# Inverting 64x64 triangular blocks from 16x16 corners instead of 32x32 corners

## What was changed

The diagonal corners become 16x16: 15 columns instead of 31, twice as many corners for each tile, and one batch for each row block (5 on the slowest core, where there were 4). Two new steps stand between the load of the inverses and T2: TA and TB multiply, on TensorE, the 16x16 inverses with the 16x16 part of the matrix between them, and join two of them to a 32x32 inverse and, for what needs it, its transpose. Their result passes through ScalarE (TA) and VectorE (TB, which adds the diagonal part). The corners travel through DRAM in another layout: MS and LX move whole rows of 64 numbers, LB and SI rows of 16 numbers, and two zero fills are stored once per core. In the scheduler the costs and ranks of the steps are changed too, and the deep ring of masked matrices holds 5 full tiles instead of 10 halves.

```diff
     S = 32
-    NBLK = P // S
-    BATCHES = arm.batches
-    COLUMNS = S - 1
+    E = 16
+    NBLK = P // E
+    BATCHES = arm.blocks
+    COLUMNS = E - 1
     PAIRS = (COLUMNS + 1) // 2
     KEPT = 4
     SPARE = 3
-    KR, VR, ER, VS, ML, OS = 4, 2, 2, 4, 10, 3
+    KR, VR, ER, VS, ML, OS = 4, 2, 2, 4, 5, 3
...
+            add(("TA", c), ("LX", c), ("F1", c), c and ("TB", c - 1))
+            add(("TB", c), ("TA", c), c >= 2 and ("T5", c - 2), c - 2 in OUT_TILES and ("TO", c - 2))
+            add(("T2", c), ("TB", c), c and ("T3", c - 1))
             add(("T4", c), ("T1", c), c >= 2 and ("KS", 2 * c - 2))
...
+                add(("TO", c), ("T3", c), ("P", NBK - 1, NL - 1, last_share))
...
+        def squares_of(i, dram):
+
             c0, c1 = BATCHES[i]
-            return dram[c0:c1].rearrange("c h b j i -> (c h b) (j i)")
-
-        def corner(b, tile, slot):
-            return tile[b * S:(b + 1) * S, slot, :, b % 2 * S:(b % 2 + 1) * S]
+            return dram[c0:c1].rearrange("c h p (b x) -> (c h p b) x", x=E * (H + 1))[:, 0:E * H]\
+                .rearrange("n (r k) -> n r k", k=H)[:, :, 0:E]
+
+        def rows_of(c, p, dram):
+
+            return dram[c, :, p, 0:H * H].rearrange("h (r k) -> r h k", k=H)
...
-                    for b in range(NBLK):
-                        sp.dma_start(m_d[c, :, b].rearrange("h j i -> j h i"), corner(b, m_w, c % 2)).then_inc(m_out[c % 2], 16)
+                    for p in range(2):
+                        sp.dma_start(rows_of(c, p, m_d), m_w[half(p), c % 2]).then_inc(m_out[c % 2], 16)
...
+                        sp.wait_ge(mem_ok, 8)
+                        for dram in (t_d, tt_d):
+                            flat = dram.rearrange("c h p x -> c (h p x)").rearrange("c (a k) -> a c k", a=P)
+                            sp.dma_start(flat, x[:].rearrange("p s h k -> p (s h k)")[:, 0:flat.shape[2]].unsqueeze(1)
+                                         .to_broadcast([P, NT, flat.shape[2]])).then_inc(zeros_in, 16)
...
+                    sp.dma_start(blk[0:n].rearrange("n (r k) -> n r k", k=E), squares_of(i, m_d)).then_inc(blk_in[i], 16)
...
                 elif kind == "SI":
                     i, = a
                     sp.wait_ge(inv_ok[i], 1)
+                    if i == 0:
+                        sp.wait_ge(zeros_in, 32)
                     for dram, tile in ((t_d, inv), (tt_d, inv_t)):
-                        sp.dma_start(rows_of(i, dram), tile[0:blocks_in(i)]).then_inc(inv_out[i], 16)
+                        sp.dma_start(squares_of(i, dram), tile[0:blocks_in(i)].rearrange("n (r k) -> n r k", k=E))\
+                          .then_inc(inv_out[i], 16)
                 elif kind == "LC":
                     c, = a
                     src, dst = loads_of(c)
                 elif kind == "LX":
...
+                        sp.wait_ge(m_free, M_BEFORE["TB", c - 2] + 1)
+                    for dram, tile in ((t_d, xd), (tt_d, xd_t)):
+                        for p in range(2):
+                            sp.dma_start(tile[half(p), c % 2], rows_of(c, p, dram)).then_inc(xd_in[c % 2], 16)
...
-                    nc.gpsimd.tensor_copy(m_low[:, c % ML], m_w[:, c % 2, :, S:]).then_inc(m_ok, 1)
+                    if c == 0:
+                        pool.wait_ge(tables_in, TABLES)
+                    nc.gpsimd.tensor_tensor(m_low[:, c % ML], m_w[:, c % 2], heads(m_mask), ALU.mult).then_inc(m_ok, 1)
...
+                elif kind == "TA":
+                    c, = a
+                    act.wait_ge(ta_ps, c + 1)
+                    if c:
+                        act.wait_ge(tb_ps, c)
+                    nc.scalar.activation(y16, b_m[:, 0:GH * H].rearrange("p (h k) -> p h k", h=GH), ACT.Copy, scale=-1.0)\
+                      .then_inc(m_free, 1)
...
-                below, cols = S - 1 - j, j + 1
-                m = blk[0:n].rearrange("p (j i) -> p j i", i=S)
-                t = inv[0:n].rearrange("p (i c) -> p i c", c=S)
+                below, cols = E - 1 - j, j + 1
+                m = blk[0:n].rearrange("p (j i) -> p j i", i=E)
+                t = inv[0:n].rearrange("p (i c) -> p i c", c=E)
...
+                elif kind == "TB":
+                    c, = a
+                    dve.wait_ge(tb_ps, c + 1)
+                    if c >= 2:
+                        dve.wait_ge(e_ps, c - 1)
+                        dve.wait_ge(x_ps, c - 1)
+                    nc.vector.tensor_tensor(x[:, c % 2], b_m[:, GH * H:].rearrange("p (h k) -> p h k", h=GH), xd[:, c % 2], ALU.add)
+                    for rows, cols in (((slice(0, P), slice(0, H)),) if c in OUT_TILES else [(quarter(p, 1), slice(S, H)) for p in range(2)]):
+                        last = nc.vector.tensor_tensor(u_t[rows, c % 2, :, cols], b_m[rows, 0:GH * H]
+                                                       .rearrange("p (h k) -> p h k", h=GH)[:, :, cols], xd_t[rows, c % 2, :, cols], ALU.add)
+                    last.then_inc(m_free, 1)
...
+                elif kind == "TA":
+                    c, = a
+                    pe.wait_ge(xd_in[c % 2], 64 * (c // 2 + 1))
+                    pe.wait_ge(m_ok, c + 1)
+                    wait_m("TA", c)
+                    for h in range(GH):
+                        for p in range(2):
+                            for e_ in range(2):
+                                last = nc.tensor.matmul(b_m[quarter(p, e_), h * H:(h + 1) * H],
+                                                        m_low[quarter(p, e_), c % ML, h, e_ * S:(e_ + 1) * S],
+                                                        xd[quarter(p, e_), c % 2, h], start=True, stop=True)
+                    last.then_inc(ta_ps, 1)
+                elif kind == "TB":
+                    c, = a
+                    wait_m("TB", c)
+                    for h in range(GH):
+                        for p in range(2):
+                            for e_ in range(2):
+                                at_ = slice(e_ * S, (e_ + 1) * S)
+                                last = nc.tensor.matmul(b_m[quarter(p, e_), GH * H + h * H:GH * H + (h + 1) * H],
+                                                        xd_t[quarter(p, e_), c % 2, h, at_], y16[quarter(p, e_), h], start=True, stop=True)
+                                if e_ or c in OUT_TILES:
+                                    last = nc.tensor.matmul(b_m[quarter(p, e_), h * H:(h + 1) * H], y16[quarter(p, e_), h, at_],
+                                                            xd_t[quarter(p, e_), c % 2, h], start=True, stop=True)
+                    last.then_inc(tb_ps, 1)
...
-                            last = nc.tensor.matmul(b_m[quarter(p, 1), h * S:(h + 1) * S], m_low[quarter(p, 0), c % ML, h],
+                            last = nc.tensor.matmul(b_m[quarter(p, 1), h * S:(h + 1) * S], m_low[quarter(p, 0), c % ML, h, S:],
```

More of the change, by code:

```diff
@@ L165, in schedule @@
     def schedule():
-        COLS = [0.40 + 0.0020 * (COLUMNS - j) * (j + 1) for j in range(COLUMNS)]
+        COLS = [0.34 + 0.0022 * (COLUMNS - j) * (j + 1) for j in range(COLUMNS)]
         TAKES = {
@@ L214, in takes @@
             if kind == "U":
-                return [("DVE", sum(COLS[j] for j in columns_of(what[2])) + (1.2 if COLUMNS - 1 in columns_of(what[2]) else 0.0))]
+                return [("DVE", sum(COLS[j] for j in columns_of(what[2])) + (0.4 if COLUMNS - 1 in columns_of(what[2]) else 0.0))]
             return TAKES[kind]
@@ L305, in schedule @@
         for c in range(NC):
-            add(("LX", c), ("SI", batch_of(c)), c >= 2 and ("T5", c - 2), c in OUT_TILES and ("ZO",),
-                c - 2 in OUT_TILES and ("TO", c - 2))
+            add(("LX", c), ("SI", batch_of(c)), c >= 2 and ("TB", c - 2))
             add(("LC", c), ("SO", block_of(c), LAST_V), ("ZC",), c >= KR and ("KS", 2 * (c - KR) + 2),
@@ L495, in project_and_delta @@
         x = m_.sb("x", [P, 2, GH, H])
-        u22 = m_.sb("u22", [P, 2, GH, S])
-        y5 = m_.sb("y5", [P, GH, S])
-        blk, inv, outer = m_.sb("blk", [P, S * S]), m_.sb("inv", [P, S * S]), m_.sb("outer", [P, S * S // 4])
+        u_t, y5 = m_.sb("u_t", [P, 2, GH, H]), m_.sb("y5", [P, GH, S])
+        spare_x = m_.sb("spare_x", [P, 2 * D])
+        blk, inv, outer = (spare_x[:, m * E * E:(m + 1) * E * E] for m in range(3))
         inv_t = blk
+        xd, xd_t = (spare_x[:, m:m + 2 * GH * H].rearrange("p (s h k) -> p s h k", h=GH, k=H) for m in (3 * E * E, 3 * E * E + 2 * GH * H))
+        y16 = spare_x[:, 3 * E * E + 4 * GH * H:3 * E * E + 5 * GH * H].rearrange("p (h k) -> p h k", k=H)
         half_cum, half_later = m_.sb("half_cum", [P, P]), m_.sb("half_later", [P, P])
@@ L659, in m_uses @@
         def m_uses(kind, at_):
-            kinds = ("F1", "A1", "A3", "T2", "T3") if kind in ("F1", "A1", "A3", "T2", "T3") else ("T1", "T4", "T5")
+            kinds = USES_M if kind in USES_M else ("T1", "T4", "T5")
             n = 0
@@ L666, in m_uses @@
                 n += ev[0] in kinds
```

(17 more changed lines are left out.)

68 lines of the change are left out of this document (21 added, 47 removed), and 13 rows, old and new, of tables (RANK, TAKES).

## The computation

```python
A = jnp.where(strict, jnp.einsum("bhnid,bhnjd->bhnij", kb, kc) * decay, 0.0)
eye = jnp.broadcast_to(jnp.eye(C, dtype=jnp.float32), A.shape)
T = lax.linalg.triangular_solve(eye + A, eye, left_side=True, lower=True, unit_diagonal=True)
u = jnp.einsum("bhnij,bhnjd->bhnid", T, vc * bc[..., None])
w = jnp.einsum("bhnij,bhnjd->bhnid", T, kb * jnp.exp(G)[..., None])
...
def step(S, inp):
    qk_n, u_n, w_n, qd_n, kd_n, gl_n = inp
    v_new = u_n - jnp.einsum("bhcd,bhde->bhce", w_n, S)
    o = jnp.einsum("bhcd,bhde->bhce", qd_n, S) + jnp.einsum("bhcs,bhse->bhce", qk_n, v_new)
    S = S * gl_n[..., None, None] + jnp.einsum("bhcd,bhce->bhde", kd_n, v_new)
    return S, o
```

## Baseline

| | |
|---|---|
| time, median of 3 runs | 1005.17 us (994.81 to 1049.73) |
| the profiled execution | 999.65 us, span 997.4 us on core 2 |
| the other cores' spans | 889.0, 976.8, 937.8, 881.4, 987.4, 942.3, 951.1 us |
| busy on core 2 | TensorE 842.0, VectorE 617.0, ScalarE 438.5, GpSimd 378.3 us |
| column operations, core 2 | 124 products, 57.2 us, and 124 subtractions, 56.4 us |

### Its profile

The page is one execution under the profiler, slowest core; times in us unless marked ns, Lnnn a source line. Parts: engine busy times, 40 slices in busy tenths (PEclk is TensorE's granted clock), DMA queues, the critical chain, the costliest instruction groups (busy, mean ns, idle before and its releaser), DMA issues. The chain is left out here.

```text
span 997.4 us, 15629 instructions; the slowest of 8 cores (881.4 to 997.4 us)
## 1 busy us (share of the span) xinstructions
PE 842.0 (84%) x5672; PEld 702.2 (70%) x5672; DVE 617.0 (62%) x1047; ACT 438.5 (44%) x909; POOL 378.3 (38%) x457
## 2 busy tenths in 40 slices
PE   0479889999988887685799999999939599999993
PEld 0379888888987775463587887787627488888883
DVE  0587599879999959423345444454735659675642
ACT  1575634456544555342432232333344457463540
POOL 1464535353447532121033323232400128656442
PEclk9999999999999898768899999999969699999997
DMA  3625658654343442310403304000029347655401
GB/s 97 244 67 119 146 155 142 174 112 114 111 131 105 119 101 53 68 50 22 156 18 109 128 1 135 1 1 1 1 75 351 106 169 244 221 169 199 139 22 44
DMA packets 100253, 110.19 MB, mean 110 GB/s; under 512 B 31527, under 2 KB 83239, under 8 KB 100153
## 3 DMA queue, kind: packets, MB, share of 16 engines
q1 hardware_dynamic: 100153, 108.95, 37.9%
HBM read 88.08 MB, written 20.84 MB: 109 GB/s over the span
## 5 line engine op out<-in xcount | busy, mean ns | idle before, releaser
L1418 PE MATMUL bg_ring<-bx_u,bg_kept 128*128 128x388 f32 (+6 forms) x728 | 123.9, 327 | 5.4 <-DVEq L1197 2.7
L1418 PEld LDWEIGHTS bg_ring<-bx_u,bg_kept 128*128 128x128 f32 (+1 forms) x728 | 107.7, 193 | 13.5 <-issue 7.0
L1832 POOL TENSOR_TENSOR bs_a_row<-bs_a_row,bs_c_row 128x768 f32<-128x768 f32 (+2 forms) x40 | 56.7, 1419 | 134.8 <-DVE bs_c_row L1927 134.8
L1418 PE MATMUL bg_ring<-bx_u,bg_left 128*128 128x388 f32 (+2 forms) x600 | 102.7, 331 | 4.4 <-ACT bg_stage L948 3.3
L1418 PEld LDWEIGHTS bg_ring<-bx_u,bg_left 128*128 128x128 f32 x600 | 97.9, 197 | 5.6 <-ACT bg_stage L948 3.8
L1166 DVE SCALAR_TENSOR_TENSOR bg_out<-bg_stage,bg_conv_w,bg_out 128x384 f32<-128x384 f32 (+2 forms) x120 | 86.3, 721 | 15.5 <-ACT bg_stage L948 11.4
L2008 PE MATMUL bs_acc<-bs_w_hi,bx_u 128*128 128x512 f32 x224 | 75.5, 409 | 10.6 <-DVE bs_w_lo L1907 10.6
L2008 PE MATMUL bs_acc<-bx_u,bs_w_hi 128*128 128x384 f32 (+2 forms) x320 | 74.7, 322 | 0.0
L2727 PE MATMUL bf_b_up<-bf_up_hi,bf_u_hi 128*128 128x512 f32 x176 | 69.8, 396 | 1.5 <-DVE bf_u_lo L2672 1.5
L2727 PE MATMUL bf_b_up<-bf_up_lo,bf_u_hi 128*128 128x512 f32 x176 | 69.5, 395 | 0.0
L2727 PE MATMUL bf_b_up<-bf_up_hi,bf_u_lo 128*128 128x512 f32 x176 | 69.4, 394 | 0.0
(11 more groups left out here) (278 smaller groups left out, 1961.2 us busy)
## 6 DMA issues: line engine op xcount, KB each, us to landing
bf_w_more<-w_units SPq DMA_DIRECT2D x28, 512.0 KB, 4.7
bu_d<-bx_u SPq DMA_DIRECT2D x16, 512.0 KB, 6.1
bf_w_more<-w_rows SPq DMA_DIRECT2D x16, 512.0 KB, 4.7
bx_raw<-w_units SPq DMA_DIRECT2D x16, 512.0 KB, 5.0
bx_raw<-w_rows SPq DMA_DIRECT2D x14, 512.0 KB, 5.1
bg_region<-bproj SPq DMA_DIRECT2D x26, 256.0 KB, 4.0
bx_raw<-w_in SPq DMA_DIRECT2D x12, 512.0 KB, 3.9
bx_u<-bu_d SPq DMA_DIRECT2D x4, 1536.0 KB, 8.8
```

What stands on the lines that cost most here:

```text
L1418: last = nc.tensor.matmul(to, weights(tile, wt)[:, k, 0:m], u[:, p, b % 2, k, cols], start=(j == 0), stop=(j == len(parts) - 1))
L1832: nc.gpsimd.tensor_tensor(a_row[:, r, :, 0:w], a_row[:, r, :, 0:w], c_row[:, r, :, 1:w + 1], ALU.mult)\
```

## Forecast, written ahead of the run

It took VectorE and TensorE, both close to full, to share the first stage until 410 us, the recurrence then waiting for the last inverses. From about 1002 us, 15 of 30 us earlier inverses remain as gain: 987 us, range 966 to 1009.

## Timing with the edit

Run time went up by 1.7%.

The changed kernel takes 1017.21 us (median of 7 executions, 1014.01 to 1022.3), the kernel before 1000.10 us (7 executions in the same rounds). The ratio is 1.0174, 95% interval 1.0123 to 1.0224.

A forecast was written before the change was run, and what follows sets the result against it.

The forecast's parts named there:

- VectorE's work: First stage, slowest core: columns 38 us instead of 113.6, new sums about 1 us times 14 tiles, some 60 us less.
- The small DMAs also become more: First stage: a remark that small transfers increase, with no time given.
- Of that I expect 15 us to remain: First stage: of inverses about 30 us earlier, 15 us stay as gain, as TensorE has 34 us more to do.
- 1002 us: Whole kernel: the starting time of the forecast, about 1002 us, between the median and the profiled run.
- The join products: First stage, TensorE near full: 80 records times 14 tiles at 0.03 us a record add 34 us.
- The last batch: End of the inversions: under 20 us instead of 48 with 30 short operations, so inverses can come about 30 us earlier.
- The row named for that: Slowest core, 410 to 440 us: VectorE has only 7.72 of 30 us of work, the recurrence waits for last inverses.
- The rival: TensorE sets the stage from 130 us, its 34 us find no idle time: 20 us lost, 1022 us; slower 0.16.
- Its side remark: Within the 1022 us case, first stage: joins wait for one shared bank and for transfers of 64 bytes a row; unpriced.
- The later stages: After the first stage: they stay as they are, no change in time.

The follow-up runs named there:

- short columns in the new order: Kernel before with column work cut to 15 columns and the scheduler given the change's column costs and rank: 979.0 us, ratio 0.983.

## Looking back

### Why the prediction of 987 us was wrong, and what in it held

**The range.** 966 to 1009 us did not hold the 1017 us. The direction was wrong: a gain of 15 us was forecast, 17 us were lost.

**VectorE's work was forecast nearly right.** Forecast: column work of 38 us instead of 113.6, 14 us for the sums of the joins, some 60 us less in all on the core with 14 tiles. Measured: the columns took 43.1 us and the sums 13.7 us. VectorE's whole busy time up to the end of the first stage fell by 44.3 us (335.9 to 291.6), as other operations took some 12 us longer. With the column work alone cut to 15 columns, and all else as before, it fell by 63.3 us and the kernel gained 17 us (980.6 against 997.3 us, ratio 0.9795).

**The step that failed: "The small DMAs also become more", without a price, and the two zero fills of the diff with no word.** The fills were a term put at nothing, and they are the main cause of the measured outcome. The change stores zeros over both DRAM tensors of the inverses, 2 x 1820 KB on the core with 14 tiles, on the one queue that feeds the first stage, right ahead of the first batch's corners, in a stretch in which the kernel before had its DMA engines 0.68 busy. The stores landed after 14.9 and 22.1 us; VectorE waited 13.7 us for the corners, ScalarE up to 17.8 us behind it, TensorE 12.7 us for keys, and the first columns began at 146.7 instead of 131.5 us. With the same two stores added to the kernel before, and nothing else, it took 1013.9 us instead of 999.5 us (ratio 1.018, 1.0106 to 1.0254): 14 us, on the core with 14 tiles as much as the whole change, on the one with 12 tiles less than half of it. With the fills left out of the changed kernel, 11 of its 17 us came back (1006.2 us, two executions). The diff named the size (`4 * 16 * 65` numbers for each tile, head and half) and the place of the fills; an estimate from them and the 157 GB/s at which this stretch moved data in the kernel before is 3.73 MB / 157 GB/s = 24 us, close to the 22.1 us after which the second one landed, though other transfers ran in the same time. The Trainium skill (DMA: Bandwidth & Descriptors, Queues, rings and completion order) says that each DMA engine consumes the descriptors of a queue in ring order; the trace agrees, in that a load of 96 KB issued 2 us behind the fills landed 19.4 us after its issue began, where the same loads later on took 3.4.

**A second step that failed: "Of that I expect 15 us to remain".** The 15 us were meant net of the joins. With the fills left out and the joins in, the changed kernel was not 15 us faster than the kernel before but 7 us slower (1006.2 against 999.5 us). Of the 30 us between the forecast of 987 and the measured 1017, 11 are the fills and 19 are this term (22 us, less the 2.5 us by which 1002 us lies above the 999.5 us of the kernel before). That the column work alone gained 17 us, close to 15, is no success of the sum: nothing of the change's data path was in that kernel.

**The join products: mis-sized, and their price did not follow from their size.** Forecast: 34 us of TensorE on the core with 14 tiles. Measured: the products of the first join step (TA) 9.1 us, those of the second (TB) about 15 (its two kinds overlap at 14.9 and 14.5), some 24 us; TensorE's busy time up to the end of the stage rose by 19.8 us (373.3 to 393.1). With 15 of 16 products of TA and all but one or two of TB left out the kernel gained nothing (1019.3 us): the core with 12 tiles gained 10 us, the one with 14 lost 5. On that core the last inverses came at the same time (411.0 and 411.4 us), and from there to the end of the stage TensorE was busy 63.65 us at a granted clock of 0.68 with the products left out and 55.21 us at 0.85 with them.

**What the sum left out beside the fills.** With fills and nearly all join products gone the changed kernel still takes 1006.4 us, 26 us more than with the columns cut short in the kernel before (980.6 us). On the core with 14 tiles 15 us of that are the join steps as a whole: with one product of each kept 1004.3 us, with the steps gone and their passes on ScalarE and VectorE with them 989.5 us. That it is their chain of passes is argued and not shown, as the order of the other work changed too. On the core with 12 tiles, leaving the joins out gained nothing (997.7 to 1001.4 us, against 976.9 us with short columns in the new order), and these 24 us are not assigned: transfers in rows of 64 bytes, one batch more, the shorter ring and its order are what is left. The order that the scheduler makes of the new costs is not the cause as far as the kernel with the short columns can tell: there it took 979.0 us against 980.6.

**The last batch.** Forecast: its inverses about 30 us earlier, as the recurrence waits for them from 410 to 440 us. The row named for that shows only that VectorE had little work; from 409.6 us to the end of the stage TensorE waited 2.4 us for loaded inverses. Measured: the batch takes 30 us instead of 48, issue to store, but starts at 381.4 us instead of 361.8, so its store is issued at 411.0 us, 1.4 us later than before. With the fills left out the last inverses were stored at 400.1 us, so 11 us of the delay are theirs. With short columns alone they were stored at 389.7 us and the stage ended 14.7 us earlier. TensorE was busy 77.66 of 80 us from 280 to 360 us, ahead of this batch; whether that held it up was not tried. And the last inverses are not all that counts: behind them the stage took 70.6 us where it had taken 59.9, which is 10.7 of the 12.1 us that this core lost.

**The rival.** The strongest way to the other side, 1022 us, was TensorE as the bound with joins that find no idle time. That its time came near is luck: with the join products out the kernel was no faster (1019.3 us), and it had no term for the fills. Its side remark on joins that wait for the shared bank and for small transfers is nearer to what the runs left.

**The later stages** of the core with 14 tiles stayed as forecast: from the last store of the first stage to the end core 2 took 527.9 us before (997.4 - 469.5) and 528.2 us after (1009.8 - 481.6).

### What to carry to other kernels

Price every transfer that a change adds, bytes over the rate of the stretch where it is issued, also a one-time fill that looks like setup; and see what stands behind it in the same queue, as an engine with a fixed order stops for all its work at the first wait. Run the wanted part of a change alone: here the shorter column work was worth 17 us of 997 in the old kernel, and what the change adds to get it cost twice that. Read it core by core where the cores run different sizes: twice a change that helped one core by 10 to 15 us left the time about as it was, since another core had not gained.

### What the runs showed that was not expected

Less work on TensorE did not mean less time on it. With the join products left out, the core with 14 tiles stored its last inverses at the same time, and from there to the end of the stage TensorE had 474 records instead of 722 and was busy 63.65 us at a mean granted clock of 0.68 instead of 55.21 us at 0.85. Without the fills it was the same way: 65.13 us at 0.64 instead of 60.81 us at 0.77. In these two pairs the slower clock took back more than the products left out had cost.
